# Hybrid mLSTM decoder layer: recurrent outputs transposed in 32x32 blocks instead of by TensorE

## The diff under test

In tiles 1 to 14 the eight transposes on TensorE go. VectorE turns the scaled result in 32x32 blocks into kb (1024 columns, one instruction), and 16 copies of 32 partitions by 256 columns, eight on ScalarE and eight on GpSimd, put the blocks where a full transpose has them. For that, the turning of the next keys and the scaling of the result (second_half) are done behind the fourth update instead of the seventh and the last; ScalarE scales the keys before it takes tanh of the output gates; the load of the next key squares into kb waits for the copies. The gate multiplication reads SBUF instead of PSUM. The last two output products stand behind the scores, ahead of the sample unit's work, and the others are spread otherwise among the updates.

```diff
@@ -1951,12 +1951,22 @@
     fold = kb[:, 0:TS]
     late_h, late_l = late_w
     LAST_X = 2 * TILES
+    ysq = kb[:, :].rearrange("p (k f t) -> p k f t", f=4, t=SQ)
+    IN_BLOCKS = range(1, NT - 1)
+    BLOCKS = [(a, f) for a in range(4) for f in range(4)]
+    ACT_MOVES, POOL_MOVES = BLOCKS[:8], BLOCKS[8:]
 
     OUT, SPARE, DC = (6, 7), 5, (0, 5)
     SOUT, FOLD = (1, 2), (3, 4)
 
     def unit(u):
         return u // 4, u % 4
+
+    def y_moved(t, a, f):
+        return th[t % 2].rearrange("p (k x) -> p k x", k=KM)[SQ * f:SQ * (f + 1), :, SQ * a:SQ * (a + 1)]
+
+    def turned_by_pe(t):
+        return 2 * sum(x not in IN_BLOCKS for x in range(t))
 
     def split_y(t):
         return (last_y[:, 0], last_y[:, 1]) if t == NT - 1 else (yh[:, :, :], yl[:, :, :])
@@ -2044,6 +2054,8 @@
         def key_squares(t):
             if SQUARES_FROM <= t < NT:
                 wait(sp, S["keys_turned"], t - SQUARES_FROM)
+                wait(sp, S["y_moved"], len(ACT_MOVES) * (t - SQUARES_FROM))
+                wait(sp, S["y_carried"], len(POOL_MOVES) * (t - SQUARES_FROM))
                 load_squares(sp, w, 2, kb[:, :], t, S["kb_loaded"])
 
         def gates(t):
@@ -2187,6 +2199,8 @@
         pool.wait_ge(before["qk_loaded"], 32)
         pool.wait_ge(S["set"], 3)
         for t in range(NT):
+            if t - 1 in IN_BLOCKS:
+                pool.wait_ge(S["y_carried"], len(POOL_MOVES) * (t - 1))
             ahead(t + 1)
             power("squares_ready", 4 * t + 4, ssq[:, :], msq[:, :], rinv[:, :], 0.25 / HD, "rinv_ready")
             if back_of(t) is not None:
@@ -2195,6 +2209,11 @@
                 ahead_unit(front_of(t))
             if t >= 2:
                 out_norm(t - 2)
+            if t in IN_BLOCKS:
+                pool.wait_ge(S["y_squared"], t)
+                pool.wait_ge(*((S["out_rstd"], t - 1) if t >= 2 else (S["s_rinv_ready"], back_of(t) + 1)))
+                for a, f in POOL_MOVES:
+                    pool.tensor_copy(y_moved(t, a, f), ysq[SQ * a:SQ * (a + 1), :, f, :]).then_inc(S["y_carried"], 1)
         out_norm(NT - 2)
         half_norm(NT, "s_out_squared", "s_out_begun", "s_out_mean", "s_out_rstd")
         half_norm(NT - 1, "last_squared", "last_begun", "last_mean", "out_rstd")
@@ -2240,8 +2259,10 @@
                 if h < 2:
                     if t < SQUARES_FROM:
                         pe.wait_ge(S["kw_ready"], 4 * t + 2 * h + 2)
-                else:
-                    wait(pe, S["y_gated"], 2 * (t - 1) + h - 1)
+                elif t == 1:
+                    pe.wait_ge(S["y_gated"], h - 1)
+                elif h == 2:
+                    wait(pe, S["s_vo_ready"], sum(front_of(x) is not None for x in range(t)))
                 num = bank[1 + h][:, 0:HE]
                 if t:
                     pe.wait_ge(S["qs_ready"], 4 * (t - 1) + h + 1)
@@ -2394,8 +2415,18 @@
         for t in range(NT):
             numerators(t)
             u = back_of(t)
-            parts = list(range(16)) if t else []
-            if u is not None:
+            g = iter(range(16))
+            if u is not None and t in IN_BLOCKS:
+                unit_numerator(u)
+                for j in range(8):
+                    update(t, j)
+                    for _ in range((1, 1, 1, 4, 1, 0, 0, 0)[j]):
+                        out_part(t - 1, next(g))
+                update(t, 8)
+                unit_update(t, u)
+                for _ in range(6):
+                    out_part(t - 1, next(g))
+            elif u is not None:
                 unit_numerator(u)
                 for j in range(8):
                     update(t, j)
@@ -2416,19 +2447,22 @@
                     update(t, j)
                     if j == 6 and front_of(t) is not None:
                         unit_turn_vo(front_of(t))
-                    for g in parts[2 * j:2 * j + 2]:
-                        out_part(t - 1, g)
+                    for _ in range((1, 1, 1, 5, 2, 2, 1, 1)[j] if t in IN_BLOCKS else 2 if t else 0):
+                        out_part(t - 1, next(g))
                     if t == 0 and j < 4:
                         last_group(4 + j)
             if t + 1 < NT:
                 if t + 1 < SQUARES_FROM:
                     turn_keys(t + 1)
                 scores(t + 1)
+            if t in IN_BLOCKS:
+                out_part(t - 1, 14)
+                out_part(t - 1, 15)
             if u is not None:
                 unit_turn_y(t, u)
             if front_of(t) is not None:
                 unit_front(t, front_of(t))
-            if t < NT - 1:
+            if t < NT - 1 and t not in IN_BLOCKS:
                 turn_y(t)
         for g in range(16):
             out_part(NT - 1, g)
@@ -2507,6 +2541,11 @@
             for i in range(2):
                 act.wait_ge(S["y_gated"], 2 * t + i + 1)
                 act.activation(split_y(t)[0][:, 4 * i:4 * i + 4, :], z[:, 4 * i:4 * i + 4, :], ACT.Copy).then_inc(S["y_high"], 1)
+
+        def y_moves(t):
+            act.wait_ge(S["y_squared"], t)
+            for a, f in ACT_MOVES:
+                act.activation(y_moved(t, a, f), ysq[SQ * a:SQ * (a + 1), :, f, :], ACT.Copy).then_inc(S["y_moved"], 1)
 
         def store(s):
             act.wait_ge(S["out_ready"], s + 1)
@@ -2546,10 +2585,16 @@
                 act.wait_ge(S["s_squared"], u + 1)
             else:
                 act.wait_ge(S["squares_ready"], 4 * t + 4)
-            gates(t + 1)
+            if t in IN_BLOCKS:
+                keys(t + 1)
+                gates(t + 1)
+                y_moves(t)
+            else:
+                gates(t + 1)
             if front_of(t) is not None:
                 unit_vo_back(front_of(t))
-            keys(t + 1)
+            if t not in IN_BLOCKS:
+                keys(t + 1)
             if front_of(t) is not None:
                 unit_front(front_of(t))
             y_high(t)
@@ -2650,9 +2695,17 @@
 
         def y_gate(t):
             dve.wait_ge(S["z_loaded"], 16 * (t + 1))
+            if t in IN_BLOCKS:
+                dve.wait_ge(S["y_moved"], len(ACT_MOVES) * t)
+                dve.wait_ge(S["y_carried"], len(POOL_MOVES) * t)
+                for i in range(2):
+                    zi, c = z[:, 4 * i:4 * i + 4, :], slice(512 * i, 512 * (i + 1))
+                    dve.tensor_tensor(zi, th[t % 2][:, c].rearrange("p (f t) -> p f t", f=4), zi,
+                                      ALU.mult).then_inc(S["y_gated"], 1)
+                return
             for i in range(2):
                 zi = z[:, 4 * i:4 * i + 4, :]
-                dve.wait_ge(S["y_turned"], 2 * t + i + 1)
+                dve.wait_ge(S["y_turned"], turned_by_pe(t) + i + 1)
                 dve.tensor_tensor(zi, bank[3 + i].ap().rearrange("p (f t) -> p f t", f=4), zi,
                                   ALU.mult).then_inc(S["y_gated"], 1)
 
@@ -2688,7 +2741,7 @@
             dve.wait_ge(S["th_ready"], t + 1)
             wait(dve, S["squares_ready"], 4 * t)
             wait(dve, S["s_squared"], units_before(t))
-            wait(dve, S["y_turned"], 2 * (t - 1))
+            wait(dve, S["y_gated"], 2 * (t - 1))
             dve.transpose(th[t % 2], vo[:, 1, :]).then_inc(S["o_turned"], 1)
 
         def first_half(t):
@@ -2735,6 +2788,10 @@
             for h in range(H):
                 y = th[p][:, h * HD:(h + 1) * HD]
                 dve.tensor_scalar(y, y, coef[:, h:h + 1], None, ALU.mult).then_inc(S["y_ready"], 1)
+
+        def turn_y(t):
+            dve.wait_ge(S["y_ready"], 4 * t + 4)
+            dve.transpose(kb[:, :], th[t % 2]).then_inc(S["y_squared"], 1)
 
         def n_of(u):
 
@@ -2806,13 +2863,22 @@
                 update(t, j)
                 if j in (1, 3):
                     turn_v(t + 1, j // 2)
+                if t in IN_BLOCKS:
+                    if j == 3:
+                        turn_keys(t + 1)
+                        second_half(t)
+                        turn_y(t)
+                    if j == 6 and t >= 2:
+                        final_norm(t - 2)
+                    continue
                 if j == 6:
                     turn_keys(t + 1)
                 if j == 5 and t >= 2:
                     final_norm(t - 2)
                 if j in (4, 5) and t == 0:
                     last_add(j - 4)
-            second_half(t)
+            if t not in IN_BLOCKS:
+                second_half(t)
             if t == NT - 1:
                 update(t, 8)
                 add(t - 1, (0,))
```

## The computation

```python
D_MODEL = 1024; SEQ = 2048; ML_HEADS = 4; ML_HEAD_DIM = 256; DEC_BATCH = 8; DEC_SEQ = 8
...
def hybrid_layer(x, mem_k, mem_v, C0, n0, m0, conv0,
                 g_norm, w_in, b_if, g_head, conv_w, conv_b, w_out):
    B, T, _ = x.shape
    xn = rms_norm(x, g_norm)
    proj = xn @ w_in
    (q, k, v, o_pre, z_ml, i_pre, f_pre,
     b_g, c_g, xc, z_cv, q_x, z_x) = split_in(proj)
    ...
    h, C, n, m = mlstm_chunkwise(heads(q), heads(k) * (ML_HEAD_DIM ** -0.5), heads(v),
                                 i_pre, logf, C0, n0, m0)
    h = jax.nn.sigmoid(heads(o_pre)) * h
    h = rms_norm(h, g_head.reshape(ML_HEADS, ML_HEAD_DIM))
    y_ml = h.reshape(B, T, ML_WIDTH) * jax.nn.silu(z_ml)
    ...
    y = jnp.concatenate([y_ml, y_cv, y_xa], axis=-1) @ w_out
    return (x + y, C, n, m, conv_new)
```

## The kernel as it stood

| | |
|---|---|
| time, median of 3 | 2019.79 us (2015.61 to 2021.42) |
| the profiled execution | 2021.7 us, its span 2019.8 us |
| TensorE clock granted, mean | 0.999 of full speed |
| TensorE matmuls busy | 2008.2 us, 99% of the span |
| VectorE / ScalarE / GpSimd busy | 1474.5 us, 73% / 912.9 us, 45% / 874.6 us, 43% |
| share of TensorE in the chain that ended last | 93% |
| first and last matmul of the transposes at L2342 | 1620.8 and 1986.6 us, 128 matmuls |
| TensorE's idle time from 1640 to 2019 us | 1.0 us, one wait, before L2225 for VectorE's L2725 |
| ScalarE's key scaling (L2458), idle before it from 1716 to 1987 us | 29.4 us, for VectorE's block transpose L2682 |

### Profiler output for the unedited kernel

One profiled execution on the slowest core, in us unless ns is written; L12 is line 12 of the kernel. 1 busy time (PEld: TensorE's weight loads), 2 busy tenths in 40 slices (PEclk: granted clock), 3 DMA queues, 4 the chain that ended last, 5 costly groups with the idle time before them and its releaser, 6 DMA issues.

```text
span 2019.8 us, 34158 instructions
## 1 busy us (share of the span) xinstructions
PE 2008.2 (99%) x12151; PEld 1877.8 (93%) x12151; DVE 1474.5 (73%) x2336; ACT 912.9 (45%) x1863; POOL 874.6 (43%) x721
## 2 busy tenths in 40 slices
PE   9999999999999999999999999999999999999998
PEld 6999999999999999999999999998888888888886
DVE  7777787798778877897778767654445468777775
ACT  5554445445444455454454455442324333433332
POOL 2556555585555565575555555520000122222220
PEclk9999999999999999999999999999999999999999
DMA  6655667555646676555445566578746788888765
GB/s 205 155 142 142 150 152 162 128 141 124 152 122 152 158 171 134 137 143 122 120 131 138 126 157 144 134 212 188 172 115 183 201 250 261 272 239 237 235 180 121
DMA packets 600151, 333.69 MB, mean 165 GB/s; under 512 B 331296, under 2 KB 563888, under 8 KB 599984
## 3 DMA queue, kind: packets, MB, share of 16 engines
q1 hardware_dynamic: 561824, 312.90, 59.5%
q10 hardware_dynamic: 37008, 14.43, 2.9%
q0 software_dynamic: 1152, 4.19, 0.6%
HBM read 237.87 MB, written 93.58 MB: 164 GB/s over the span
## 4 chain that ended last, share of the span: by engine, by line
PE 93%; DVE 2%; SPq 2%; DMA 1%; issue 1%; ACT 0%; POOL 0%; DVEq 0%; POOLq 0%; ACTq 0%
PE bank L742 21%; PE bank L744 21%; PE bank L743 21%; PE bank L2294 3%; PE bank L2296 2%; PE bank L2295 2%; PE bank L2264 2%; PE bank L2249 2%; PE bank L1650 1%; PE bank L1651 1%; PE bank L1652 1%; PE bank L1636 1%; PE bank L1639 1%; PE bank L1637 1%; PE bank L1601 1%; PE bank L1566 1%
## 5 line engine op out<-in xcount | busy, mean ns | idle before, releaser
L742 PE MATMUL bank<-xh,wh 128*128 128x352 f32 x2688 | 869.3, 323 | 0.9 <-DVE stage L1111 0.9
L744 PE MATMUL bank<-xh,wl 128*128 128x352 f32 x2688 | 867.0, 323 | 0.0
L743 PE MATMUL bank<-xl,wh 128*128 128x352 f32 x2688 | 863.6, 321 | 0.0
L1093 DVE TENSOR_TENSOR wl<-raw,wh 128x512 fp32r<-128x512 f32 x384 | 407.4, 1063 | 166.5 <-ACT wh L881 165.5
L742 PEld LDWEIGHTS bank<-xh,wh 128*128 128x128 f32 x2688 | 504.6, 188 | 3.8 <-issue 2.0
L743 PEld LDWEIGHTS bank<-xl,wh 128*128 128x128 f32 x2688 | 507.4, 189 | 0.3 <-issue 0.2
L744 PEld LDWEIGHTS bank<-xh,wl 128*128 128x128 f32 x2688 | 506.3, 188 | 0.0
L903 ACT ACTIVATE snap<-bank 128x352 f32<-128x352 f32 x384 | 178.5, 465 | 374.3 <-PE bank L744 374.2
L881 ACT ACTIVATE wh<-raw 128x512 fp32r<-128x512 f32 x384 | 240.6, 628 | 156.8 <-PE bank L744 155.6
L1093 DVE TENSOR_TENSOR wl<-wt,wh 128x512 fp32r<-128x512 f32 x288 | 246.8, 860 | 85.1 <-ACT wh L881 84.2
L692 POOL TENSOR_TENSOR stage<-snap 128x352 f32<-128x352 f32 x96 | 100.8, 1050 | 440.7 <-ACT snap L903 428.1
(11 more groups left out here) (346 smaller groups left out, 2599.0 us busy)
## 6 DMA issues: line engine op xcount, KB each, us to landing
raw<-in_w_in SPq DMA_DIRECT2D x72, 1024.0 KB, 5.8
raw<-in_w_in SPq DMA_DIRECT2D x48, 512.0 KB, 5.6
scr_vob<-stage SPq DMA_DIRECT2D x192, 88.0 KB, 3.6
scr_qk<-stage SPq DMA_DIRECT2D x48, 352.0 KB, 5.2
raw<-scr_qk SPq DMA_DIRECT2D x16, 1024.0 KB, 8.8
area<-scr_vob SPq DMA_DIRECT2D x32, 512.0 KB, 8.0
scr_acc<-x_res SPq DMA_DIRECT2D x17, 512.0 KB, 6.2
m_acc<-scr_acc SPq DMA_DIRECT2D x17, 512.0 KB, 7.6
```

Source lines behind the costliest of these rows:

```text
L742: pe.matmul(out, wh[:, b, k, :], xh[:, b, k, :], start=(first and k == 0), stop=False, skip_group_check=True)
L743: pe.matmul(out, wh[:, b, k, :], xl[:, b, k, :], start=False, stop=False, skip_group_check=True)
L744: m = pe.matmul(out, wl[:, b, k, :], xh[:, b, k, :], start=False, stop=(k == 3), skip_group_check=True)
L1093: dve.tensor_tensor(low, source(q, b), high.bitcast(F32), ALU.subtract).then_inc(S["w_low"], 1)
```

## Forecast, written ahead of the run

TensorE was taken to bound the recurrence. Seven even tiles saving 6.4 us and seven odd ones losing about 4 gave 2 us less; the forecast was 2016.5 us, a little under that sum, range 2005 to 2025.

## Timing with the edit

The kernel needs nearly the same time, 0.36% more.

| | before | after |
|---|---|---|
| median of 11 runs each, taken side by side | 2021.04 us (2015.61 to 2026.91) | 2027.38 us (2021.24 to 2032.63) |
| ratio after / before | | 1.0036, 95% interval 1.0025 to 1.0046 |
| span of the profiled execution | 2019.8 us | 2026.4 us |

The kernel became slower by 0.36%, 7.3 us (0.0036 x 2021), with an interval of 5 to 9 us.

The account below looks back on a forecast made before the run.

Parts of the forecast that it names:

- The eight transposes take 0.91 us of a tile, 12.7 us in all: TensorE, before the next numerator: the removed transposes free 0.91 us per tile, at most 12.7 us over fourteen tiles.
- Odd tiles wait 1.1 us before the seventh update and 0.4 more elsewhere: TensorE in odd tiles: waits about 1.1 us at the seventh update, some 0.4 before the ninth and at the second.
- Even tiles keep the whole 0.91 us: Even tiles: twelve products ahead of the seventh update cover VectorE's work, so seven tiles save 6.4 us.
- The two products behind the scores cover the score weights as well as the transposes did: TensorE behind the scores: two moved output products, 0.69 us each, hide VectorE's score weights as well as the transposes did.
- Copies fall in idle time, and key squares land in time: Eight copies each on ScalarE and GpSimd fall in idle time; key squares have most of a tile to land.
- More can go right than wrong: Reason given, about the odd tiles' wait, for predicting 2016.5 us, a little under the sum of the terms.
- The way to slower: Odd tiles: VectorE's queue later, instructions stretched by GpSimd's copies, waits 2 us and more a tile, 2026 us; slower 0.18.

## Looking back

### Why the prediction was wrong

The prediction was 2016.5 us with a range to 2025; the kernel took 2027.38 us, 7.3 us more than before by the ratio.

**The main cause.** TensorE waits for VectorE at state updates, where it had practically never waited: 8.2 us of idle time from 1640 to 1970 us, where the kernel before had one idle stretch of 1.0 us and none at a state update. The largest wait is that of odd tiles. VectorE got a 1.25 us block transpose between the fourth update and the fifth, behind the turning of keys and the scaling; TensorE's seventh update, which needs VectorE's fifth, waits 1.08 us for it. Two output products moved in front of that seventh update shortened the odd tile from 27.25 to 26.18 us; the block transpose cut to 32 columns brought it to 26.22 us and the kernel to a ratio of 1.0001 to the one before. A second, separate wait comes from the two products put ahead of the sample unit's front or turn: with the sample unit's work put first the even tile shortened by 0.56 us and the odd one by 0.32. With both orders mended the kernel took 2016.36 us, 0.22% less than before. A third one, smaller, is before the ninth update of odd tiles, 0.40 us. It isn't the block transpose's: with that cut short, seventh to ninth still took 1.27 us. The products that stood between the seventh and the ninth update had been moved ahead of them, and the two engines now hand over to each other with nothing between.

**The eight transposes take 0.91 us of a tile, 12.7 us in all.** Right as a ceiling: the transposes are gone from the queue. But even with both orders mended a pair of tiles is 48.15 us against 49.25, 1.1 of the 1.8 us that two tiles can give. Of the rest 0.29 us stands before the ninth update of the odd tile (1.17 us from the seventh instead of 0.88). About 0.4 us is spread over the scores, the products behind them and the first numerator, a tenth of a microsecond each; no run took that apart.

**Odd tiles wait 1.1 us before the seventh update and 0.4 more elsewhere.** The mechanism and the size of the first were right, 1.08 us measured. The other 0.4 was too little: the ninth update alone waits 0.40, and the waits at the second and third, which I counted into the same 0.4, are 0.32 more. The reason given for both, a late front of the sample unit, holds for the 0.32, which went with the sample unit's work put first, and not for the ninth update. The odd tile lost 1.03 us net, not 0.6; seven tiles, 3 us of the miss.

**Even tiles keep the whole 0.91 us.** This step failed. They kept 0.16 us (23.03 to 22.87), and seven tiles make 5.3 us of the miss, the largest part. I followed VectorE through the block behind the fourth update, where even tiles do have time, and took the lateness at a tile's start into account only for odd ones. In even tiles the turn of the sample unit now also comes behind the two products, so the gate multiplication starts 0.41 us behind the numerators' start (1750.85) where it had started 0.03 ahead (1747.69). Before and after:

```profile
1747.66 1.28 DVE L2656 TENSOR_TENSOR area<-bank,area 128x512 f32<-128x512 f32 x2
```

```profile
1751.26 1.55 DVE L2703 TENSOR_TENSOR area<-m_wide,area 128x512 f32<-128x512 f32 x2
```

It takes longer as well, and so does the split into high and low halves behind it (2.12 us for 1.83). VectorE ends its first half, the reciprocal, 7.49 us behind the numerators' start instead of 6.66. And the products are spread otherwise, with one instead of two behind each of the first updates, so TensorE asks for the third update 2.26 us behind the first and not 3.6, just when VectorE is late: 0.44 us waited. With 3.6 us the wait would have been covered; this is read from the rows, no run put the products back. With the sample unit's work done ahead of the two products the gate multiplication started 0.55 us ahead of the numerators and the wait went, down to 0.2 us in three of seven even tiles.

**The two products behind the scores cover the score weights as well as the transposes did.** Right for the weights: TensorE shows no wait for them. What this step left out is that the two products stand in front of what VectorE needs from the sample unit, while the transposes had stood behind it.

**Copies fall in idle time, and key squares land in time.** Right: the copies end 6.8 us before the gate multiplication, VectorE's turning of the keys has no idle time in front of it, so the load isn't waited for, and with all 16 copies in place a shortened turn alone brought the time back.

**"More can go right than wrong" with the wait.** No row spoke for that, and it moved the number the wrong way. The rows' own sum was 2017.6 us; with even tiles at 0.16 and odd ones at a loss of 1.03 it would have been 2025.9, and another 1.3 us is the kernel before itself, at 2021.04 us in this comparison instead of 2019.79.

**The way to slower: over 2 us of waits in each odd tile, VectorE's instructions stretched by GpSimd's copies, 2026 us.** The time came close, the mechanism did not. The waits in an odd tile are 1.8 us together, and the copies stretch next to nothing: VectorE's accumulation beside them took 1.32 us instead of 1.28. The other part lies in the even tiles, which this way to slower left out.

### What to carry to other kernels

When work leaves the bounding engine, follow the engine that inherits it from the start of the period to its end, in each kind of period, and ask at each handover whether the bounding engine now asks sooner than before. Independent work of that engine belongs directly in front of the instruction that would wait, and instructions whose results another engine's queue stands waiting for go ahead of independent ones. The same block turn cost 0.36% with one order and gave 0.22% with another.

### What the runs showed of the hardware that I had not expected

VectorE's gate multiplication slowed when its operand moved from PSUM to SBUF, and only where GpSimd ran. Before, with a PSUM operand, all 32 of its halves took nearly the same (min, median, max in ns):

```profile
L2656 DVE TENSOR_TENSOR area<-bank,area x32: 677/680/691, 1622.8 to 1987.2; 128x512 f32<-128x512 f32 x32
```

After, with both operands in SBUF, the 14 halves that belong to odd tiles:

```profile
L2703 DVE TENSOR_TENSOR area<-m_wide,area x14: 677/680/1760, 1649.8 to 1952.7; 128x512 f32<-128x512 f32 x14
```

The slow ones lie beside GpSimd's work, as at the start of the even tile at 1700 us, where VectorE's two halves and GpSimd's mask addition (an addition of a 128x512 mask to the gates) were:

```profile
1700.33 2.36 DVE L2703 TENSOR_TENSOR area<-m_wide,area 128x512 f32<-128x512 f32 x2
1700.69 1.45 POOL L2155 TENSOR_TENSOR work<-area,mask 128x512 f32<-128x512 f32 x1 [7.12 <-DMA area<-scr_a]
```

2.36 us instead of 1.28; the second half ended 0.55 us behind the addition. TensorE's idle time before that tile's third update was 0.88 us, where five of the seven even tiles have 0.29 or 0.30. GpSimd was late here for a load of the gates, so a collision as long as this one comes and goes from run to run. In the kernel before, the same addition ran beside the multiplication and neither took longer:

```profile
1747.72 1.27 POOL L2143 TENSOR_TENSOR work<-area,mask 128x512 f32<-128x512 f32 x1 [13.29 <-DVE work L2618]
```

Its multiplication started at 1747.66 and took 1.28 us. A longer multiplication need not cost anything: with the sample unit's work put first it took 2.2 or 2.4 us in most tiles, started about a microsecond earlier, and TensorE waited less. The Trainium skill, page "SBUF — State Buffer", section "SBUF: two separate sides", says that a VectorE instruction with two SBUF inputs and a GpSimd one that reads SBUF exclude each other for a whole instruction; these rows agree, in that the second half took 1.76 us instead of 0.68 while the mask addition took 1.45, and in that all halves with one operand in PSUM took 0.69 us or less.

GpSimd's copy of a 32x256 block took 0.40 us at the median and ScalarE's 0.41, so that a transpose made of one VectorE instruction and 16 copies occupied three engines for 1.25, 4.5 and 3.5 us in place of 0.91 us of TensorE. The Trainium skill, page "VectorE: DVE Perf Modes", section "The three transpose paths", says that VectorE turns 32x32 blocks only; the change's 16 copies per tile put those blocks in their places.
